# GpSimd builds half of the first-key one-hots of a dense tile's weight build, eleven gathered dots move into that stage, and a weight transpose moves one query step

## The diff under test

In the tail, GpSimd makes `one_hot_i` of every odd job (65, 67, ..., 95) with four tensor_scalar operations, behind a semaphore of its own; VectorE leaves these out. VectorE takes four dots before job 64 and one behind each of the jobs 68, 72, ..., 92; GpSimd's gathers from the ninth row of the last three tiles on are issued between its one-hots. Eleven fewer rows remain for the column stage (the ten before its first column stay). Apart from that the turn of the second gathered tile's weights moves from query step (0, 1) to (0, 2), with that tile's last dots behind step (0, 1)'s one-hots rather than ahead of them, and one merge starts at column 0 rather than 1.

```diff
-    (1, {("query", 0, 2): 1, ("query", 0, 3): 1,
+    (1, {("query", 0, 3): 2,
...
-ROWS_FIRST = 10
+TAIL_FIRST = 2 * JOBS_PER_TILE
+CHAIN_ROWS = 4
+TAIL_DOTS = {n: 1 for n in range(TAIL_FIRST + 4, W_JOBS, 4)}
+TAIL_ISSUES = {TAIL_FIRST + 4: QUARTERS, **{TAIL_FIRST + 5 + n: 1 for n in range(CHAIN_ROWS)},
+               **{n + 5: 1 for n in TAIL_DOTS if n + 5 < W_JOBS}}
+TAIL_ROWS = CHAIN_ROWS + len(TAIL_DOTS)
+ROWS_FIRST = 10 + TAIL_ROWS
...
-MERGE_AT = {1: (2, PARTS_SENT[EARLY] * PIECE), 9: (3, 0), 26: (4, 0)}
+MERGE_AT = {0: (2, PARTS_SENT[EARLY] * PIECE), 9: (3, 0), 26: (4, 0)}
...
-TURN_AFTER = (0, 1)
+TURN_AFTER = (0, 2)
...
+def by_pool(n):
+    return n > TAIL_FIRST and n % 2 == 1
...
                 pe.wait_ge(one_hot_scaled, n + 1)
+                if by_pool(n):
+                    pe.wait_ge(tail_hot_ready, (n - TAIL_FIRST + 1) // 2)
...
+            def tail_hots(n):
+                d, first = n // JOBS_PER_TILE, n % JOBS_PER_TILE * TOKENS_EACH
+                if n == TAIL_FIRST + 1:
+                    moved(pool, LAST_GROUP[1], "chosen", d)
+                filled(pool, LAST_GROUP[1], "w", n - 2)
+                at1 = n % 2 * TOKENS_EACH
+                for r in range(TOKENS_EACH):
+                    ins = nc.gpsimd.tensor_scalar(one_hot_i[:, at1 + r, :], iota[:],
+                                                  chosen(d)[0][:, first + r:first + r + 1], None, ALU.is_equal)
+                    if r == TOKENS_EACH - 1:
+                        ins.then_inc(tail_hot_ready, 1)
+
+            tail_row = ROW["u", EARLY, RING - QUARTERS]
+            for n in range(tail_row):
+                issue(n)
+            for job in range(TAIL_FIRST, W_JOBS):
+                if by_pool(job):
+                    tail_hots(job)
+                for n in range(tail_row, tail_row + TAIL_ISSUES.get(job, 0)):
+                    issue(n)
+                    tail_row = n + 1
+            for n in range(tail_row, len(ORDER)):
+                issue(n)
...
-                step(nc.vector.tensor_tensor(one_hot_i[:, at1:at1 + TOKENS_EACH, :],
...
+                if not by_pool(n):
+                    step(nc.vector.tensor_tensor(one_hot_i[:, at1:at1 + TOKENS_EACH, :],
...
                     if (c, step_) == TURN_AFTER:
-                        dot(EARLY * SLOTS - dotted[0])
                         weigh(1)
                     for n in early_weights(c, step_):
                         one_hots(n)
+                    if (c, step_ + 1) == TURN_AFTER:
+                        dot(EARLY * SLOTS - dotted[0])
...
-            for n in range(2 * JOBS_PER_TILE, W_JOBS):
+            rows(CHAIN_ROWS)
+            for n in range(TAIL_FIRST, W_JOBS):
                 one_hots(n)
+                rows(TAIL_DOTS.get(n, 0))
...
-            rows(ROWS_FIRST)
+            rows(ROWS_FIRST - TAIL_ROWS)
```

More of the change, by code:

```diff
@@ L477, in encoder_kernel @@
         parts_ready, one_hot_ready, one_hot_scaled = sem("parts_ready"), sem("one_hot_ready"), sem("one_hot_scaled")
+        tail_hot_ready = sem("tail_hot_ready")
         block_stored = sems("block_stored", 2)
@@ L1367, in _, with issue @@
         def _(pool):
-            for n, (what, k, s) in enumerate(ORDER):
+            def issue(n):
+                what, k, s = ORDER[n]
                 b, t = GATHERED[k]
@@ L1834, in one_hots @@
                 at1 = n % 2 * TOKENS_EACH
-                step(nc.vector.tensor_tensor(one_hot_i[:, at1:at1 + TOKENS_EACH, :],
-                                             iota[:].unsqueeze(1).to_broadcast([P, TOKENS_EACH, N_KEYS]),
-                                             i[:, first:first + TOKENS_EACH].unsqueeze(2).to_broadcast(
-                                                 [P, TOKENS_EACH, N_KEYS]), ALU.is_equal))
+                if not by_pool(n):
+                    step(nc.vector.tensor_tensor(one_hot_i[:, at1:at1 + TOKENS_EACH, :],
+                                                 iota[:].unsqueeze(1).to_broadcast([P, TOKENS_EACH, N_KEYS]),
+                                                 i[:, first:first + TOKENS_EACH].unsqueeze(2).to_broadcast(
+                                                     [P, TOKENS_EACH, N_KEYS]), ALU.is_equal))
                 for r in range(by_vector(n)):
```

## The computation

```python
N_KEYS = 128; N_EXPERTS = N_KEYS * N_KEYS; PEER_HEADS = 8; PEER_TOPK = 16
...
q = (xc @ w_query).reshape(C, PEER_HEADS, 2, PEER_HALF)
s = jnp.einsum('chpd,hpkd->chpk', q, sub_keys).astype(jnp.float32)
sv, si = lax.top_k(s, PEER_TOPK)
cand = (sv[:, :, 0, :, None] + sv[:, :, 1, None, :]).reshape(C, PEER_HEADS, PEER_TOPK * PEER_TOPK)
cidx = (si[:, :, 0, :, None] * N_KEYS + si[:, :, 1, None, :]).reshape(C, PEER_HEADS, PEER_TOPK * PEER_TOPK)
top_s, pos = lax.top_k(cand, PEER_TOPK)
idx = jnp.take_along_axis(cidx, pos, axis=-1)
gate = jax.nn.softmax(top_s, axis=-1).astype(xc.dtype)
u = expert_u[idx]
a = jnp.einsum('cd,chkd->chk', xc, u)
hid = jax.nn.gelu(a, approximate=False) * gate
return jnp.einsum('chk,chkd->cd', hid, expert_v[idx])
```

## The kernel as it stood

| | before |
|---|---|
| median of 3 runs (us) | 2833.72 (2831.86 to 2844.81) |
| the profiled execution's own time, its span (us) | 2830.04, 2828.2 |
| TensorE matmul busy | 2595.0 us, 92% |
| VectorE busy | 2090.5 us, 74% |
| GpSimd busy | 1585.3 us, 56% |
| ScalarE busy | 538.5 us, 19% |
| software DMA queue (the gathers) | 671.17 MB, 61.6% of 16 engines' span |
| all DMA, mean | 352 GB/s |
| chain that ended last | PE 29%, DVE 26%, DMA 26%, issue 10%, POOL 5%, ACT 3% |

### Profiler output for the unedited kernel

One profiled execution on the slowest core, in us unless ns is written; L12 is line 12 of the kernel. 1 busy time (PEld: TensorE's weight loads), 2 busy tenths in 40 slices (PEclk: granted clock), 3 DMA queues, 4 the chain that ended last, 5 costly groups with the idle time before them and its releaser, 6 DMA issues.

```text
span 2828.2 us, 30906 instructions
## 1 busy us (share of the span) xinstructions
PE 2595.0 (92%) x9957; PEld 1546.1 (55%) x9957; DVE 2090.5 (74%) x4622; ACT 538.5 (19%) x1206; POOL 1585.3 (56%) x1284
## 2 busy tenths in 40 slices
PE   7999989998778998998699999899999999999998
PEld 6867867784225475554454454454544455444454
DVE  1232978988518867789799988977877777877786
ACT  2141141211018015554510000100000000100101
POOL 0000265467755765445178787687766666666662
PEclk9999999999989998999899999999999999999999
DMA  7538789999997998999899999999999999999994
GB/s 241 187 125 302 269 311 409 396 338 331 331 372 239 341 405 300 336 336 323 286 381 405 410 375 413 374 411 413 413 413 413 413 413 413 413 413 414 408 413 189
DMA packets 305988, 996.18 MB, mean 352 GB/s; under 512 B 26432, under 2 KB 107200, under 8 KB 276672
## 3 DMA queue, kind: packets, MB, share of 16 engines
q0 software_dynamic: 184320, 671.17, 61.6%
q1 hardware_dynamic: 69664, 292.02, 26.5%
q10 hardware_dynamic: 51872, 31.46, 3.6%
HBM read 932.68 MB, written 61.87 MB: 352 GB/s over the span
## 4 chain that ended last, share of the span: by engine, by line
PE 29%; DVE 26%; DMA 26%; issue 10%; POOL 5%; ACT 3%; another core or an unknown queue 1%; DVEq 0%; POOLq 0%; ACTq 0%
DMA ring<-in_expert_v,idx 15%; PE bank L703 10%; DMA ring<-in_expert_u,idx 9%; PE bank L691 8%; DVE ring L1423 7%; POOL ring L1388 3%; PE bank L981 3%; PE o_bank L971 2%; DVE h L1423 2%; DVE region_c L1423 2%; PE bank L762 2%; PE o_bank L723 1%; DVE region_b L1440 1%; DVE consts L1841 1%; DMA region_c<-in_expert_u,idx 1%
## 5 line engine op out<-in xcount | busy, mean ns | idle before, releaser
L1388 POOL DMA_INDIRECT ring<-in_expert_u,idx x468 | 609.9, 1303 | 654.9 <-DVE idx L1726 292.0
L981 PE MATMUL bank<-wslot,gate_attn 128*128 128x512 f32 x1536 | 697.3, 604 | 56.8 <-DVE gate_attn L1775 52.8
L971 PE MATMUL o_bank<-region_a,wslot 128*128 128x384 f32 x2048 | 681.3, 486 | 0.0
L1388 POOL DMA_INDIRECT ring<-in_expert_v,idx x428 | 501.4, 1172 | 294.9 <-issue 115.0
L971 PEld LDWEIGHTS o_bank<-region_a,wslot 128*128 128x128 f32 x2048 | 389.0, 190 | 298.0 <-issue 60.3
L981 PEld LDWEIGHTS bank<-wslot,gate_attn 128*128 128x128 f32 x1536 | 293.9, 193 | 417.5 <-issue 322.5
L1423 DVE CUSTOM_DVE_ANT_0 ring<-ring,h 128x1024 f32<-128x1024 f32 x380 | 451.6, 1222 | 64.4 <-DMA ring<-in_expert_u,idx 60.1
L1440 DVE SCALAR_TENSOR_TENSOR region_b<-ring,dots,region_b 128x1024 f32<-128x1024 f32 x256 | 328.5, 1284 | 124.5 <-DMA ring<-in_expert_v,idx 104.6
L1291 ACT ACTIVATE gate_attn<-o_bank 128x384 f32<-128x384 f32 x128 | 62.9, 491 | 1278.1 <-PE o_bank L971 1238.9
L703 PE MATMUL bank<-region_b,wslot 128*128 128x256 f32 (+1 forms) x768 | 230.0, 457 | 1.6 <-ACT region_b L1018 1.6
L703 PE MATMUL bank<-region_a,wslot 128*128 128x256 f32 (+1 forms) x768 | 226.3, 452 | 1.0 <-ACT region_a L1018 1.0
(11 more groups left out here) (215 smaller groups left out, 2882.9 us busy)
## 6 DMA issues: line engine op xcount, KB each, us to landing
wslot<-in_expert_uT SPq DMA_DIRECT2D x64, 1024.0 KB
wslot<-in_expert_v SPq DMA_DIRECT2D x64, 1024.0 KB
wslot<-kept_weights SPq DMA_DIRECT2D x53, 1024.0 KB
kept_weights<-wslot SPq DMA_DIRECT2D x29, 1024.0 KB, 8.7
expert_weights<-region_p ACTq DMA_DIRECT2D x24, 1024.0 KB
wslot<-in_w_in SPq DMA_DIRECT2D x13, 1024.0 KB
region_p<-expert_weights SPq DMA_DIRECT2D x8, 1536.0 KB, 12.6
region_s<-expert_weights SPq DMA_DIRECT2D x7, 1536.0 KB
```

What stands on the lines that cost most here:

```text
L971: ins = nc.tensor.matmul(dense_in[q][:, 0:DENSE_T], u_cols[slot][:, k, :], mergeds[1][:, k, T - DENSE_T:T], start=(k == 0), stop=(k == KD ...
L981: ins = nc.tensor.matmul(dense_out[2 * t + n][:], hidden[q][:, t * P:(t + 1) * P], v_cols[slot][:, n * 512:(n + 1) * 512], start=start, st ...
L1388: nc.gpsimd.indirect_dma_start(ring_row(n), None, expert_u if what == "u" else expert_v, bass.IndirectOffsetOnAxis(ap=ids, axis=0)).then_i ...
```

## Timing with the edit

The edit cost 1.2% of the run time.

The changed kernel takes 2869.77 us (median of 10 runs, 2861.77 to 2876.89) where the kernel before takes 2834.1 us (10 runs, 2826.53 to 2844.81): a ratio of 1.0121, 95% interval 1.0102 to 1.0140. That is outside the range that was forecast, and on the other side. The profiled execution of the changed kernel took 2856.84 us (span 2855.0 us), the shortest of its executions; the traces therefore show 26.8 us of the 35.7 us between the medians.

A forecast was written before the change was run, and what follows sets the result against it. VectorE was taken to pace the tail, TensorE and the supply of rows the column stage. With -9 us from moved gathers, 1 to 2 us of tail cost and about zero for the turn, it predicted 2826 us, range 2810 to 2843.

The forecast's parts named there:

- What bounds the tail: In the tail, VectorE sets the pace, busy 19.85 of 22 us; the change takes 11 us from it.
- the tail's length: In the tail, 11 us leave VectorE and eleven dots (13 us) enter; its time stays about as it is.
- GpSimd's hand-over: In the tail, this and the busier DMA together cost 1 to 2 us.
- The rival: In the tail, GpSimd one-hots of 1.05 us add some 30 us, about 2850 us; slower by over 0.5%: chance 0.15.
- The later turn: For the second tile's weights in the query stage: only reorders VectorE's work, about zero.
- The gathers: Eleven rows, 14 us of transfers, move from column stage to tail; about two thirds reaches the end, -9 us.

## Afterwards

### Why the prediction was wrong

**The main cause.** The changed kernel is 1.2% slower (2869.77 against 2834.1 us) mostly because the tail, the 32 jobs that build the last dense tile's expert weights, takes 81.9 us in place of 63.0: four one-hots on GpSimd for every odd job make a loop that is longer than VectorE's two jobs were. With GpSimd's one-hots alone added to the kernel before, the tail takes 80.7 us and the kernel is 0.96% slower (interval 0.62 to 1.29); with GpSimd making two of the four and VectorE the other two, the tail takes 64.3 us and the kernel is as fast as before (ratio 1.0008, 0.9988 to 1.0027). The eleven dots, put into the tail with VectorE making all one-hots, lengthen it as well, to 77.3 us (0.34% slower), but the two do not add: with both, and without the later turn, the tail takes 82.9 us and the kernel is 0.61% slower. GpSimd's halved part together with the dots was not run.

The loop is to be read in the timeline of the changed kernel's tail, GpSimd and TensorE alone:

```profile
1436.10 2.63 POOL L1416 TENSOR_SCALAR consts<-iota,idx 128x128 f32<-128x128 f32 x4 [0.29 <-PE bank L776]
1438.99 3.75 PE L776 MATMUL bank<-consts 128*128 128x128 f32 x16 [1.54 <-ACT consts L1278]
1441.13 2.81 POOL L1416 TENSOR_SCALAR consts<-iota,idx 128x128 f32<-128x128 f32 x4 [2.39 <-PE bank L776]
...
1444.09 1.10 POOL L1404 DMA_INDIRECT ring<-in_expert_u,idx  x1 [0.16 <-issue]
1444.19 2.02 PE L776 MATMUL bank<-consts 128*128 128x128 f32 x16 [1.45 <-POOL consts L1416]
1445.42 3.42 POOL L1416 TENSOR_SCALAR consts<-iota,idx 128x128 f32<-128x128 f32 x4 [0.23 <-PE bank L776]
```

In the kernel before, VectorE's one-hots of the first keys follow each other like this, a row for each job:

```profile
1399.29 0.69 DVE L1835 TENSOR_TENSOR consts<-iota,idx 128x512 f32<-128x512 f32 x1
...
1400.90 0.69 DVE L1835 TENSOR_TENSOR consts<-iota,idx 128x512 f32<-128x512 f32 x1
...
1402.51 0.69 DVE L1835 TENSOR_TENSOR consts<-iota,idx 128x512 f32<-128x512 f32 x1
```

There are two sets of one-hot buffers, and all odd jobs use the same one. GpSimd's four one-hots take 2.63 us; 0.26 us later TensorE begins with the job (the row puts its wait down to ScalarE, whose operation had been over for 1.5 us); only when that job is through may GpSimd begin the next odd one, at 1441.13. These steps follow one another and none overlaps the next: 2.6 to 2.8 us, a hand-over of 0.2 to 0.3 us, and 1.2 us of product, or about 2 us where TensorE runs at its lower clock. From the start at 1399.12 to that at 1445.42 ten pairs pass, 4.63 us each; before, VectorE's own pace was 1.61 us a job, 3.22 us a pair. Sixteen pairs at 1.41 us more are 23 us; 19 are seen, since the first pairs were late before as well. The clock adds to the loop: in this tail, where TensorE stands and waits for GpSimd, its granted clock averages 0.62 to 0.77 of full speed, and two jobs take 3.75 us (granted clock 0.50, 1.2 GHz) in place of 2.02 (1.00, 2.4 GHz). But the loop is too long at either clock: from one start of GpSimd to the next it is 5.03 us over the slower product above and 4.29 us over the faster one, both above 3.22.

**What bounds the tail: right, but not carried through.** The prediction read VectorE as the engine that set the tail's pace, and took 11 us from it. The trace agrees: its one-hots of first keys fell from 22.1 to 11.5 us. The step that failed is the next one, that the tail's length should stay as it was, with 1 to 2 us for GpSimd's hand-over. The tail grew by 18.9 us. That sum asked what VectorE and ScalarE would have left to do in a pair of jobs, and never put GpSimd's part of a pair into the ring of buffers it has to pass. GpSimd was taken to be free because it had stood 48.7 us; but it was given latency, not only work. In the run with its one-hots alone it is still idle for 26.6 us of the tail, waiting for TensorE, while TensorE waits for it.

**The rival had the mechanism.** The strongest way to the other side was named as GpSimd's four one-hots filling the time of a pair, with a tail some 30 us longer and 2850 us. It was made to hang on a price of 1.05 us each, borrowed from a gather's issue. They take 0.60 us (0.71 in the mean), and the loop is too long even so, because TensorE's product and the hand-over lie in it as well. That its 2850 us lie nearer to the 2869.77 us measured than the forecast's 2826 does not make its sum right: the tail grew by 19 us and not 30, and the later turn and the wait for the first columns' weights were not in it. The Trainium skill (GPSIMD Engine Reference, section Performance versus the Vector engine) gives a tight loop about 1.8 cycles an element at best and 769 ns for 512 elements, by which the loop over 128 elements would be an estimate of 0.19 us; it names the dispatch of each instruction beside that, without a figure for GpSimd. The trace has 0.60 us for the whole operation, three times as long, and that decides.

**The later turn: judged to cost nothing, and it seems to cost some.** The prediction said that it only reorders VectorE's work. It does, but the dots had filled a wait for TensorE: moved behind the next two jobs' one-hots they leave VectorE idle for 9.28 us, and start 14.9 us after the stage's first one-hot in place of 3.1 us. The stretch up to the last choices is 8.6 us longer. By itself the later turn makes the kernel 0.25% slower (interval 0 to 0.50, so nothing is not ruled out).

**The gathers: perhaps right in sign, the size not shown.** Eleven rows fewer were to shorten the column stage, by about 9 us in the end. In the changed kernel TensorE's wait for the masked columns is 43.1 us where it was 52.8 over the whole stage, and the stage is 4.1 us shorter. The other traces do not make this a measured gain: with the same rows moved the wait is 45.4 us (VectorE making all one-hots) and 59.6 us (the tail's change without the later turn) and the stage takes 1406.2 and 1415.1 us; without them moved the wait is 53.9 to 56.4 us and the stage takes 1408.5 to 1414.9 us. With GpSimd's one-hots in place, adding the dots takes the kernel from 0.96% above the kernel before to 0.61% above it (2863.26 to 2856.65 us, 6.6 us), although these intervals overlap. One merge that starts a column earlier came with the dots in every run and was not tried alone. What the prediction missed is that the dots have a price where VectorE sets the pace: with VectorE making all the one-hots, the dots and their gathers lengthen the tail by 14 us, and the kernel is 0.34% slower (0.17 to 0.51). In these runs they paid, if at all, only in a tail that GpSimd's one-hots had already stretched.

**What stays open.** The two parts measured by themselves, the later turn and the change of the tail, make 0.25% and 0.61%, together 0.86%; the whole change measures 1.21%. Their intervals do reach it, but nothing here shows whether the parts add more than their sum. The wait for the first columns' weights is another cost of a late tail: none before, 5.70 us in the changed kernel, 12.02 us without the later turn, 13.95 us with GpSimd's one-hots alone. A likely reason is that VectorE, relieved of the last job, runs ahead into ten dots: beside these GpSimd's last one-hots took longer (single ones up to 2.48 us, the median is 0.60), and their gathers get to the DMA engines ahead of the last store. The dots begin 1.8 us before that store is issued in the kernel before, and 4.2, 8.2 and 7.0 us before it in the three others. That was read from the traces and not tested.

### What to carry to other kernels

Before work goes to an idle engine, write down the loop that it enters: its time for one buffer, the consumer's time for that buffer and the two hand-overs, against the pace of the same number of buffers now. With two sets of buffers and one engine always on the same set, these lie end to end, and an engine that is idle half of the time can still set the pace; a smaller share for it, here two operations of four, brought the old pace back at once. And work that seems to wait at an odd place may be what fills another engine's time: look at what the engine would wait for in the hole before moving it.

### What the runs showed of the hardware

- A GpSimd tensor_scalar of 128 x 128 float32 takes 0.60 us (median of 64; the shortest 0.59 us), where VectorE makes four such one-hots in one operation of 0.69 us. For 16 operations of VectorE (11 us), GpSimd was busy 44.9 us in the tail.
- What VectorE did meanwhile went with how long such a GpSimd operation took: 16 of the 64 took 0.76 to 1.66 us, and each of them ran beside a first-key one-hot (tensor_tensor) or a dot of VectorE; the other 48 took 0.69 us or less.
- TensorE's granted clock followed the gaps: averaged over 22 us in the middle of the tail it was 1.00 in the kernel before, 0.77 after the change, and 0.95 with GpSimd's part halved. Two jobs' products took 2.02 us at 1.00 and 3.75 us at 0.50 in the same tail.
